# The experts that the last blocks of a PEER layer compute densely: voted from key scores for three blocks, in place of counted from choices for two

## The edit

The dense part covers the last three blocks in place of two. Its experts are chosen before the choices exist: for each head VectorE takes the eight best key scores of each half, makes masks of the keys that reach the 2nd, 4th and 8th best, and TensorE adds the products of the masks (2 with 8, 4 with 4, 8 with 2) over three blocks and eight heads; the counting with one-hots is gone. The key scores are stored by block in place of by head for this. The choices of the second half are made in another order and pace (9 rows each for the first 16, then 12; before it was 16 once, then 5 or 6). Lookups of a block's heads are made beside the rows, block by block, and turn each head's indices into halves there. Consumer steps come later than their producers: a tile of u takes 8 rows instead of 5, and its copy, matmuls and gelu stand 3, 4 to 11 and 14 rows after its transposes. Tiles of u use two buffers, those of v four. The products with v now have six banks (three blocks by two halves), issued at four matmuls in three rows.

```diff
-    BLOCKS = 2
+    BLOCKS = 3
     FIRST = NB - BLOCKS
     BATCH = 8
     CHUNK = 32
-    CONST = 600
-    HIST = 670
-    TOP = HIST + 46
-    LOOK = (TOP + 6, 786)
-    APART = (4, 8)
-    U0 = 745
-    PLACE = 830
-    V0 = 922
+    CONST = 524
+    VOTE = 529
+    LEVELS = (2, 4, 8)
+    TOP = 594
+    LOOK = ((600, 4), (658, 12), (786, 9))
+    U0, U_APART = 616, 8
+    PLACE = (752, 798, 862)
+    V0 = 912
...
+        heads = [self.VOTE + 8 * h for h in range(PH)]
+        self.best = {R: h for h, R in enumerate(heads)}
+        self.mask = {R + 2 + j: (h, j) for h, R in enumerate(heads) for j in range(3)}
+        self.vote = {R + 5: h for h, R in enumerate(heads)}
...
+        look = [at + apart * h for at, apart in self.LOOK for h in range(PH)]
+        batches = [(R + 2 * j, 2 * n + j) for n, R in enumerate(look) for j in range(2)]
+        self.look, self.take_key, self.ask = ({R + after: m for R, m in batches} for after in (0, 2, 3))
+        self.answer = {R + 8: n for n, R in enumerate(look)}
+        apart = self.U_APART
+        turns = [self.U0 + apart * i for i in range(T)]
+        self.fetch_u = {R: i for i, R in enumerate([self.TOP + 16, self.TOP + 17] + [R + 11 for R in turns[:-2]])}
+        self.turn, self.turned = ({R + after: i for i, R in enumerate(turns)} for after in (0, 3))
+        self.unit = {R + 4 + k: (i, k) for i, R in enumerate(turns) for k in range(KT)}
+        self.gelu = {R + 14: i for i, R in enumerate(turns)}
...
+        ready = lambda h: 474 + 2 * TOPK * h // 2
+        left = [[(b, h) for h in range(PH)] for b in (H, H + 1)]
+        R, order = TOPK * (PH * H - 2), []
+        while left[0] or left[1]:
+            queue = left[0] if left[0] and ready(left[0][0][1]) <= R else left[1]
+            order.append((*queue.pop(0), 9))
+            R += 9
+        order += [(b, h, 12) for b in (H + 2, H + 3) for h in range(PH)]
...
+        weight_sets = [mix_b[:, :, :].rearrange("p k t -> p (k t)")[:, 0:10 * many].rearrange("p (i t) -> p i t", t=many),
+                       scratch[:, 0:5 * many].rearrange("p (i t) -> p i t", t=many),
+                       old_4[:, 384:384 + many].rearrange("p (i t) -> p i t", t=many)]
+        weights = [weight_sets[0][:, i, :] for i in range(10)] + [weight_sets[1][:, i, :] for i in range(5)] + [weight_sets[2][:, 0, :]]
...
+        masks = [bf(old[:, many * j:many * (j + 1)]).rearrange("p (b h n) -> p b h n", h=2, n=NKEYS) for j in range(3)]
...
+                if R in dense.best:
+                    h = dense.best[R]
                     have(count[0])
-                    index = late_index[:, HB - dense.BLOCKS + c, :]
-                    put(nc.vector.tensor_scalar(halves_u[:, 0, :], index, 7, None, ALU.logical_shift_right))
-                    have(put(nc.vector.tensor_scalar(halves_u[:, 1, :], index, NKEYS - 1, None, ALU.bitwise_and)))
-                    put(nc.vector.tensor_copy(halves_b[:, c, :, :], halves_u[:, :, :]))
-                for q in dense.hist.get(R, ()):
-                    c, m = divmod(q, P // dense.BATCH)
+                    dve.wait_ge(side_kept, 4 * (h + 1))
+                    for b in range(dense.BLOCKS):
+                        for c in range(2):
+                            put(nc.vector.max(eighths[:, b, c, :], scores[:, b, 2 * h + c, :]))
+                if R in dense.mask:
+                    h, j = dense.mask[R]
                     have(count[0])
-                    if q >= 2:
-                        dve.wait_ge(counted, q - 1)
-                    slots = slice(dense.BATCH * m, dense.BATCH * (m + 1))
-                    for hot, half in ((hot_2, 1), (hot_1, 0)):
-                        nc.vector.tensor_tensor(hot[q % 2], iota8, halves_b[:, c, half, slots].unsqueeze(1).broadcast_to([P, P, dense.BATCH]),
-                                                ALU.is_equal).then_inc(keys_hot, 1)
+                    dve.wait_ge(voted, h)
+                    level = dense.LEVELS[j] - 1
+                    shape = [P, dense.BLOCKS, 2, NKEYS]
+                    nc.vector.tensor_tensor(masks[j], scores[:, 0:dense.BLOCKS, 2 * h:2 * h + 2, :],
+                                            eighths[:, :, :, level].unsqueeze(3).broadcast_to(shape), ALU.is_ge).then_inc(masked, 1)
...
+                    if m % 2 == 0:
+                        both = slice(dense.BATCH * part, dense.BATCH * (part + 2))
+                        index = late_index[:, HB - dense.BLOCKS + c, both]
+                        have(count[0])
+                        dve.wait_ge(index_ready, position(PH * (dense.FIRST + c) + part // 2) + 1)
+                        put(nc.vector.tensor_scalar(halves_u[:, 0, :], index, 7, None, ALU.logical_shift_right))
+                        have(put(nc.vector.tensor_scalar(halves_u[:, 1, :], index, NKEYS - 1, None, ALU.bitwise_and)))
+                        have(put(nc.vector.tensor_copy(halves_b[c][:, :, both], halves_u[:, :, :])))
...
+                    dve.wait_ge(gate_ready, position(PH * (dense.FIRST + c) + h) + 1)
+                    have(put(nc.vector.tensor_tensor(matched, asked_ps[(dense.FIRST + c) % 2],
+                                                     halves_b[c][:, 0, slots].unsqueeze(2).broadcast_to([P, TOPK, T]), ALU.is_equal)))
...
+                    begin = 0
+                    for tiles in weight_sets:
+                        w = tiles[:, :, first:first + dense.CHUNK]
+                        nc.vector.tensor_tensor(w, gates[:, begin:begin + tiles.shape[1], :], w, ALU.mult).then_inc(weighted, 1)
+                        begin += tiles.shape[1]
...
-                for q in dense.count.get(R, ()):
-                    pe.wait_ge(keys_hot, 2 * (q + 1))
-                    if q == 0:
-                        pe.wait_ge(q_ready, 2 * PH)
-                    for r in range(dense.BATCH):
-                        last = nc.tensor.matmul(counts, hot_2[q % 2][:, :, r], hot_1[q % 2][:, :, r], start=q == 0 and r == 0,
-                                                stop=q == dense.BLOCKS * P // dense.BATCH - 1 and r == dense.BATCH - 1)
-                    last.then_inc(counted, 1)
+                if R in dense.vote:
+                    h = dense.vote[R]
+                    pe.wait_ge(masked, 3 * (h + 1))
+                    if h == 0:
+                        pe.wait_ge(out_ready, HB)
+                    for b in range(dense.BLOCKS):
+                        for j in range(3):
+                            last = nc.tensor.matmul(counts, masks[j][:, b, 1, :], masks[2 - j][:, b, 0, :],
+                                                    start=h == 0 and b == 0 and j == 0,
+                                                    stop=h == PH - 1 and b == dense.BLOCKS - 1 and j == 2)
+                    last.then_inc(voted, 1)
...
-                if R in dense.value:
-                    i, bank = dense.value[R]
+                for i, bank in dense.value.get(R, ()):
                     c, half = divmod(bank, 2)
-                    n = T + i
                     if bank == 0:
-                        pe.wait_ge(tile_landed[n % 4], 16 * (n // 4 + 1))
+                        pe.wait_ge(v_landed[i % 4], 16 * (i // 4 + 1))
                         if i == 0:
-                            pe.wait_ge(weighted, 4 * dense.BLOCKS)
-                    last = nc.tensor.matmul(side[bank], weights[i][:, c * P:(c + 1) * P], tiles[n % 4][:, half * HALF:(half + 1) * HALF],
+                            pe.wait_ge(weighted, 12 * dense.BLOCKS)
+                            pe.wait_ge(rows_added, 2)
...
+                    last = nc.tensor.matmul(v_bank[bank], weights[i][:, c * P:(c + 1) * P], v_raw[i % 4][:, half * HALF:(half + 1) * HALF],
                                             start=i == 0, stop=i == T - 1)
-                    if bank == 3:
+                    if bank == 2 * dense.BLOCKS - 1:
                         last.then_inc(v_full if i == T - 1 else v_used, 1)
```

More of the change, by code:

```diff
@@ L2261 @@
     CHUNK = 32
-    CONST = 600
-    HIST = 670
-    TOP = HIST + 46
-    LOOK = (TOP + 6, 786)
-    APART = (4, 8)
-    U0 = 745
-    PLACE = 830
-    V0 = 922
+    CONST = 524
[6 more added lines that the diff above has]
+    V0 = 912
     def __init__(self):
-        T, per, many = self.TILES, P // self.BATCH, self.BLOCKS * P // self.BATCH
+        T, per = self.TILES, P // self.BATCH
@@ L2273, in __init__ @@
         H = NB // 2
[L2274 to L2280, removed]
-        self.top = {self.TOP + j: j for j in range(4)}
-        look = [self.LOOK[n // PH] + self.APART[n // PH] * (n % PH) for n in range(self.BLOCKS * PH)]
-        self.look, self.turn_key, self.take_key, self.ask = {}, {}, {}, {}
@@ L2284, in __init__ @@
[L2284 to L2301, removed]
@@ L2303, in __init__ @@
+        self.gelu = {R + 14: i for i, R in enumerate(turns)}
+        self.flip = {at: c for c, at in enumerate(self.PLACE)}
+        self.part = {at + 3 + j: (c, j) for c, at in enumerate(self.PLACE) for j in range(3)}
```

(52 more changed lines are left out.)

165 lines of the change are left out of this document (71 added, 94 removed).

## What the kernel has to compute

```python
def _peer(xn, w_pq, sub_keys, u, v_emb):
    """PEER: product-key retrieval over PEER_N single-neuron experts.
    xn: (B,S,D); w_pq: (D, PEER_HEADS*PEER_DQ); sub_keys: (H,2,NKEYS,DQ/2);
    u, v_emb: (PEER_N, D)."""
    B_, S_, D = xn.shape
    T = B_ * S_
    H, K = PEER_HEADS, PEER_TOPK
    xt = xn.reshape(T, D)
    q = (xt @ w_pq).reshape(T, H, 2, PEER_DQ // 2)
    s = jnp.einsum('thpd,hpnd->thpn', q, sub_keys).astype(jnp.float32)
    top_s, top_i = lax.top_k(s, K)
    cand_s = top_s[:, :, 0, :, None] + top_s[:, :, 1, None, :]
    cand_i = top_i[:, :, 0, :, None] * PEER_NKEYS + top_i[:, :, 1, None, :]
    best_s, best_j = lax.top_k(cand_s.reshape(T, H, K * K), K)
    expert = jnp.take_along_axis(cand_i.reshape(T, H, K * K), best_j, axis=-1)
    gate = jax.nn.softmax(best_s, axis=-1)

    nb = T // PEER_TOK_BLOCK

    def block(args):
        xb, eb, gb = args
        ub = u[eb]
        act = jax.nn.gelu(jnp.einsum('thkd,td->thk', ub, xb).astype(jnp.float32),
                          approximate=False)
        w = (gb * act).astype(xb.dtype)
        return jnp.einsum('thk,thkd->td', w, v_emb[eb])

    out = lax.map(block, (xt.reshape(nb, PEER_TOK_BLOCK, D),
                          expert.reshape(nb, PEER_TOK_BLOCK, H, K),
                          gate.reshape(nb, PEER_TOK_BLOCK, H, K)))
    return out.reshape(B_, S_, D)
...
    h = h + _peer(_rmsnorm(h, g_ffn[i]), w_pq[i], sub_keys[i], peer_u[i], peer_v[i])
    return _rmsnorm(h, g_final)
```

## The kernel as it stood

| | |
|---|---|
| time, median of 3 runs | 3418.97 us (3418.9 to 3420.35) |
| the profiled execution | 3426.36 us, span 3424.5 us |
| PE busy | 2738.8 us (80%) |
| DVE busy | 2409.7 us (70%) |
| ACT busy | 2243.1 us (66%) |
| POOL busy | 1345.7 us (39%) |
| DMA queue 0 (the gathers) | 1014.09 MB, 74.1% of 16 engines' span |
| mean granted TensorE clock | 0.894 |

### One profiled run, no edit

The page is one execution under the profiler, slowest core; times in us unless marked ns, Lnnn a source line. Parts: engine busy times, 40 slices in busy tenths (PEclk is TensorE's granted clock), DMA queues, the critical chain, the costliest instruction groups (busy, mean ns, idle before and its releaser), DMA issues.

```text
span 3424.5 us, 46842 instructions
## 1 busy us (share of the span) xinstructions
PE 2738.8 (80%) x16110; PEld 2095.7 (61%) x16110; DVE 2409.7 (70%) x5751; ACT 2243.1 (66%) x4066; POOL 1345.7 (39%) x1158
## 2 busy tenths in 40 slices
PE   8999989988988878787778677776659778888885
PEld 6777567765666655555654544445547666778654
DVE  5554444467788876766776768999996766678656
ACT  3222642337778876877887867777775667677777
POOL 0000200035554544443444434344444545455775
PEclk9999999999998899898799799996677889978898
DMA  3001242169999999999999999999999999889998
GB/s 117 19 32 38 76 146 98 62 246 400 417 420 417 403 420 420 420 418 417 412 411 419 421 418 405 385 399 369 378 361 397 379 398 364 308 311 366 382 403 317
DMA packets 198350, 1112.02 MB, mean 325 GB/s; under 512 B 32192, under 2 KB 47840, under 8 KB 76129
## 3 DMA queue, kind: packets, MB, share of 16 engines
q0 software_dynamic: 152064, 1014.09, 74.1%
q1 hardware_dynamic: 46050, 94.97, 7.8%
HBM read 1173.94 MB, written 11.54 MB: 346 GB/s over the span
## 4 chain that ended last, share of the span: by engine, by line
DVE 21%; DMA 19%; PE 18%; ACT 12%; issue 7%; POOL 1%; DVEq 0%; POOLq 0%; ACTq 0%; another core or an unknown queue 0%
DMA early_rows<-in_uv,choice_index 11%; PE expert_acc L3521 9%; DVE scores L3042 7%; DMA rows<-in_uv,choice_index 3%; ACT early_rows L3221 3%; ACT rows L3221 3%; DMA rows<-in_uv,expert_sk 2%; DVE early_rows L3042 2%; ACT expert_wt L3215 2%; DMA early_rows<-in_uv,expert_sk 1%; PE expert_side L3281 1%; ACT L3213 1%; ACT expert_wt L3213 1%; PE expert_acc L3393 1%; PE expert_side L3270 1%
## 5 line engine op out<-in xcount | busy, mean ns | idle before, releaser
L3521 PE MATMUL expert_acc<-ident,rows 128*128 128x128 f32 x4072 | 636.2, 309 | 336.8 <-ACT rows L3221 335.9
L3521 PEld LDWEIGHTS expert_acc<-ident,rows 128*128 128x128 f32 x4072 | 532.0, 160 | 520.3 <-ACT rows L3221 478.4
L3521 PE MATMUL expert_acc<-ident,early_rows 128*128 128x128 f32 x4096 | 632.2, 308 | 253.7 <-ACT early_rows L3221 251.3
L3521 PEld LDWEIGHTS expert_acc<-ident,early_rows 128*128 128x128 f32 x4096 | 533.6, 159 | 441.6 <-ACT early_rows L3221 408.5
L3221 ACT ACTIVATE early_rows<-early_rows,expert_wt 128x1024 f32<-128x1024 f32 x512 | 588.6, 1150 | 16.7
L3221 ACT ACTIVATE rows<-rows,expert_wt 128x1024 f32<-128x1024 f32 x510 | 586.1, 1149 | 16.6
L3213 ACT ACTIVATE expert_wt<-expert_dot 128x1 f32<-128x1 f32 x1024 | 202.0, 197 | 584.7 <-DVE expert_dot L3042 581.1
L2028 POOL DMA_INDIRECT rows<-in_uv,choice_index x256 | 316.9, 1238 | 406.3 <-PE expert_acc L3521 358.9
L2028 POOL DMA_INDIRECT early_rows<-in_uv,choice_index x256 | 319.2, 1247 | 336.0 <-PE expert_acc L3521 290.8
L3042 DVE CUSTOM_DVE_ANT_0 rows<-rows,expert_xn 128x1024 f32<-128x1024 f32 x256 | 312.8, 1222 | 143.8 <-DMA rows<-in_uv,choice_index 143.3
L3042 DVE CUSTOM_DVE_ANT_0 early_rows<-early_rows,expert_xn 128x1024 f32<-128x1024 f32 x256 | 312.6, 1221 | 124.0 <-DMA early_rows<-in_uv,choice_index 122.3
(11 more groups left out here) (497 smaller groups left out, 5066.8 us busy)
## 6 DMA issues: line engine op xcount, KB each, us to landing
H<-in_x SPq DMA_DIRECT2D x8, 1024.0 KB, 10.3
expert_w_raw<-in_w_pq SPq DMA_DIRECT2D x16, 512.0 KB, 10.6
stick_w_raw<-in_w_feat SPq DMA_DIRECT2D x8, 512.0 KB, 3.6
tok_w_raw<-in_w_tok SPq DMA_DIRECT2D x8, 512.0 KB, 3.7
out_w_raw<-in_w_out SPq DMA_DIRECT2D x8, 512.0 KB, 3.8
mkv_w_raw<-in_w_mk SPq DMA_DIRECT2D x16, 256.0 KB, 4.0
mkv_w_raw<-in_w_mv SPq DMA_DIRECT2D x16, 256.0 KB, 3.1
pq_w_raw<-in_w_mq SPq DMA_DIRECT2D x8, 512.0 KB, 3.8
```

The lines of the kernel that those rows point to most:

```text
L3521: last_mm = nc.tensor.matmul(acc[:, k * P:(k + 1) * P], rows[R % ROWS][:, D + k * P:D + (k + 1) * P], co.ident[:, :], start=b >= dense.FIR ...
```

## Forecast, written ahead of the run

From about row 480 VectorE and the row gathers were taken to pace the kernel in turn. Gains of 25 to 30, 25 and few us summed to about 57 us: 3362 us, range 3315 to 3408, faster at 0.84.

## On the chip

The edit saved 1.5% of the run time.

| | before | after |
|---|---|---|
| time, median | 3419.66 us (3418.9 to 3428.62, 4 runs) | 3368.66 us (3363.95 to 3374.89, 4 runs) |
| ratio | | 0.9846, 95% interval 0.9823 to 0.9869 |
| span of the profiled execution | 3424.5 us | 3373.2 us |
| gathers' queue | 1014.09 MB | 1001.19 MB |
| mean granted TensorE clock | 0.894 | 0.911 |

The account below looks back on a forecast made before the run.

Parts of the forecast that it names:

- the lookup stage: 2830 to 3230 us before the change: 185 gathers, about 12 of them expert tiles, read as 2.3 us a row.
- the saturated stretch: From about row 480: 2.65 us a row, 380 us against about 410; 25 to 30 us gained together with the counting.
- its three terms: The row rate while 16 choices take 144 rows: 1.3 + 9.3/9 + 0.3, given as 2.65 us a row.
- The votes themselves: Added on VectorE: per head six maxima of 0.28 us and three masks, together some 35 us by estimate.
- Rows 624 to 830: Remaining choices, 16 tile copies, two lookups: VectorE about 2.45 us a row, 505 us against about 530; 25 us gained.
- The counting: 2560 to 2700 us, removed: 2.75 us a row, VectorE waiting 34.3 us for TensorE beside 41.4 us of one-hot work.
- The tail: The last 194 rows: about 2.2 us a row, with few us gained.
- The total of skipped bytes: Gathers: 22% of three blocks, 88 MB skipped, 12 MB more than before, worth up to 30 us.
- a third lookup and placement: Pays for part of the skipped bytes: 16 more batches, one-hots 0.69 us on VectorE, half as many columns again on TensorE.
- the first term: The counting and the saturated stretch together: 25 to 30 us of the forecast gain.
- its three stretches: Counting with saturated stretch 25 to 30 us, middle (rows 624 to 830) 25 us, tail few us.

## Review

### Why the time came out as predicted, and the reasons did not

**The main cause: consumer steps moved later.** In the kernel before, VectorE's copy of a tile of u stood one row after TensorE's transposes of it, and a lookup's answer one row after the last matmuls that it reads (now it is three rows in both cases). The dot products of the next rows stand behind such a step in VectorE's program, so its idle time there (91.6 us ahead of copies and answers, 9.1 with the change) held back the rows, the release of their buffers and the next gathers. With the steps later and nothing else changed, the kernel before took 3380.7 us, 36.3 us less, of the 51 us that the whole change brings (ratio 0.9896 against 0.9846). With the kernel after and its steps put back early it took 3475.5 us, 107 us more than with them late and 1.6% above the kernel before: without the later steps, the rest of the change loses. The prediction never named these waits and had no term for the later steps in its sum. It read 2.3 us a row in the lookup stage as the price of the work there, and did not ask why VectorE was 73% busy and the gathers at 342 GB/s in that same stretch (2830 to 3230 us). That question was open in the trace of the kernel before.

One part is left open. TensorE's granted clock was lower where VectorE waited: 0.83 against 0.92 in rows 640 to 768 of the kernel after with early and with late steps (271.9 and 240.6 us busy for the same matmuls), and 0.88 against 0.95 in rows 768 to 896 of the kernel before (251.8 and 231.6 us). The slower matmuls may have lengthened the waits, and no run separates that from the place of the steps.

The Trainium skill, "Perfetto Trace Analysis", section "Optimization Strategy", says to find the gaps on the engine that matters and the semaphore that each gap waits for. Here the gaps ahead of the copies and the answers came to 43.6 and 48.0 us, each more than the 34.3 us ahead of the counting's one-hots, the only one that the prediction read.

**Rows 480 to 624, the saturated stretch, forecast at 25 to 30 us together with the counting: 17.8 us.** They took 393.2 us, 2.73 us a row, against 411.0; the forecast was 2.65 a row (its three terms add up to 2.63) and 380 us. The rate before was read right, the rate after was too low. The votes themselves cost what was estimated: 22.9 us of masks and 10.0 us of maxima against 35.

**Rows 624 to 830, forecast at 25 us: 47.1 us.** They took 513.0 us against 560.1. The rate after was nearly right (2.49 us a row against a forecast of 2.45); what was mis-sized is the rate before, 2.72 us a row where the forecast's 530 us over 206 rows implies 2.57, which lies below even the 2.75 that it read for the counting. With the later steps alone the kernel before took 527.2 us for these rows, 32.9 us less, about the size of the missing term (30 us).

**The counting: worth less than its waits.** The prediction named it as the first thing removed and pointed at its 34.3 us of waits. It stands in rows 670 to 716, which took 132.0 us before and 112.4 after. With half of it left out of the kernel before, its waits were gone, but rows 640 to 768 gained only 12.1 us, as VectorE waited 65.3 us for gathers there in place of 16.7, and the whole kernel gained nothing that can be measured (ratio 1.0001, interval 0.9985 to 1.0016), with 11.5 MB more gathered.

**The tail, forecast at a few us: it lost.** Rows 830 to the end took 422.6 us against 415.3, and from row 896 on 284.5 against 265.8. The total of skipped bytes was forecast at 88 MB and is 89.3 MB (22.2% of three blocks). But the last two blocks alone skipped 9343 expert rows before and 7323 after, and 16.5 MB more is gathered there. Of these, 10.9 MB come from voting in place of counting, as the voted kernel with two dense blocks shows (1025.03 MB against 1014.09), and the rest from spreading the same number of dense experts over three blocks. From row 896 on the gathers run at 393 GB/s for 0.99 of the time, so they pace the tail; the prediction counted the sum of the bytes, and not where they lie. The Trainium skill, "DMA: Bandwidth & Descriptors", section "Measured (HBM→SBUF, 128 partitions, SWDGE, issued from GpSimd)", has 425 GB/s for a single core at 16 MB; the trace of the kernel before agrees with 419 GB/s from 1200 to 1600 us, at a DMA share of 1.01.

**The third block: worth almost nothing net.** With the gathers of block 5 (rows 640 to 768) brought back and its dense work kept the kernel took 3396.1 us, 27.4 us more, so that is what its skips are worth. With all else as after but only two blocks dense it took 3374.6 us, 6 us above the kernel after, and the intervals overlap. The difference of these two, 21.5 us, is what the third block's dense work costs. The prediction said that a third lookup and placement pays for part of the bytes; it pays for most of them.

**Spreading the choices matters, in the kernel after.** With the choices packed as before it took 3406.3 us, 37.6 us more. VectorE had 83 us more work in rows 480 to 640 and was 93% busy. The counting needs finished choices and the votes do not, which is what leaves room for the spread. The prediction had this right in kind and took its size within the first term.

Between the kernel before with the later steps alone (0.9896, 0.9869 to 0.9923) and the two-block kernel with votes, spread choices and later steps (0.9858, 0.9839 to 0.9876) there are 6 us by the medians and 13 by the ratios; the intervals overlap, so that this share belongs to votes and spread is likely and not shown. That the forecast of 3362 us came within 7 us of 3368.7 is luck: its three stretches were forecast at 25 to 30, 25 and a few us and brought 17.8, 47.1 and -7.3, and the largest single cause was not among its terms. The remaining 6 us, lost ahead of row 480, are within the spread of single executions: up to that row the four kernels built from the one after took 2024.5 to 2034.3 us.

### What to carry to other kernels

In a software-pipelined loop whose engines run in program order, list the idle time ahead of every consumer of another engine's work in the loop, and try moving that consumer some steps later before anything else; two engines that are both below their limits in a stretch are a reason to look for such a wait. What a wait costs depends on what stands ready to take over. In the kernel before, 91.6 us of these waits cost 36 us, as the gathers took up the rest once they were gone (0.99 of their time in place of 0.91 in rows 768 to 896); in the kernel after, whose VectorE was 92% busy in rows 640 to 768, 117 us of them cost 107 us. The two kernels differ in more than that, so the comparison suggests this and does not prove it. When work that saves transfers is widened, work out the bytes of each stretch and not the sum: the 29.4 MB saved in block 5, where VectorE was nearly full, were worth 27.4 us of the 70 us that they take at 418 GB/s, while in the tail, which the gathers pace, 10.9 MB more (393 GB/s over 284 us against 380 over 265), 28 us at 393 GB/s, went with 18.7 us more.

### What was not expected of the hardware

A matmul of the counting in the kernel before (one-hots laid out with eight slots innermost, so that each operand's elements stand 16 bytes apart) and one of the votes (masks of adjacent elements) have the same shape, 128x128 in bf16, and differ in length; first before, then after:

```profile
L3281 PEld LDWEIGHTS expert_side<-H x256: 142/146/170, 2570.0 to 2697.8; 128*128 128x128 bf16 x128
L3281 PE MATMUL expert_side<-H x256: 387/413/421, 2570.1 to 2698.0; 128*128 128x128 bf16 x128
```

```profile
L3289 PEld LDWEIGHTS expert_acc<-H x72: 97/98/152, 2188.7 to 2339.1; 128*128 128x128 bf16 x72
L3289 PE MATMUL expert_acc<-H x72: 219/219/314, 2188.9 to 2339.2; 128*128 128x128 bf16 x72
```

The medians are 413 against 219 ns. The granted clock differs between the two places too, but both traces have stretches at each of its two levels, 0.50 (1.2 GHz) and 1.00 (2.4 GHz). The counting's matmuls, in a stretch at 0.50 and in one at 1.00:

```profile
L3281 PE MATMUL expert_side<-H x25: 405/412/418, 2570.6 to 2584.0; 128*128 128x128 bf16 x25
L3281 PE MATMUL expert_side<-H x27: 389/412/417, 2584.7 to 2595.2; 128*128 128x128 bf16 x27
```

```profile
2571.00:2584.00 13.00, 12.19 (x57) 9.93 (x55) 9.45 (x15) 6.59 (x13) 3.97 (x4) 0.50 1.01 423
2585.00:2598.00 13.00, 10.64 (x66) 7.81 (x65) 9.76 (x17) 6.91 (x14) 6.71 (x5) 1.00 1.01 418
```

and those of the votes, likewise:

```profile
L3289 PE MATMUL expert_acc<-H x9: 314/314/314, 2188.9 to 2189.7; 128*128 128x128 bf16 x9
L3289 PE MATMUL expert_acc<-H x18: 219/219/219, 2208.4 to 2231.0; 128*128 128x128 bf16 x18
```

```profile
2188.20:2191.40 3.20, 3.20 (x16) 2.26 (x15) 3.13 (x16) 2.66 (x5) 0.99 (x1) 0.50 1.02 415
2192.00:2235.00 43.00, 34.23 (x202) 22.19 (x200) 40.37 (x114) 28.53 (x53) 20.03 (x17) 1.00 1.01 416
```

The votes' matmuls follow the clock: 314 ns at the low level, 219 at the high one. The counting's take 412 ns at both, so the clock does not make them slow. Matmuls overlap, so the time from one start to the next says what each costs: in the traces its median is 233 to 234 ns for the counting's at either level, and 107 and 56 ns for the votes'. The layout is the likely cause, and no run changed it alone. The Trainium skill, "SBUF — State Buffer", section "Door 1: The DMA port swizzle (why `[64,N]` ≈ `[32,N]`)", has 16-byte lines in SBUF and a penalty for each access that goes on to a new line, as every element of the one-hots does; these traces are in line with it and do not prove it.
